# Spreading the mLSTM gate rows over 128 partitions: selector matmuls in place of a DRAM round trip with broadcast DMAs

### What does this kernel compute?

```python
bc = jnp.cumsum(lf, axis=-1)
mt = bc + jnp.maximum(m[..., None], lax.cummax(li - bc, axis=2))
log_d = bc[..., :, None] - bc[..., None, :] + li[..., None, :] - mt[..., :, None]
dmat = jnp.exp(jnp.where(tri, log_d, -jnp.inf))
inter = jnp.exp(bc + m[..., None] - mt)
sqk = jnp.einsum('bhtd,bhsd->bhts', qi, ki) * dmat
num = inter[..., None] * jnp.einsum('bhtd,bhde->bhte', qi, c) + jnp.einsum('bhts,bhse->bhte', sqk, vi)
...
decay = jnp.exp(bc[..., -1] + m - m_end)
c_new = decay[..., None, None] * c + jnp.einsum('bhsd,bhse->bhde', wk, vi)
```

### Which lines change?

The trip through DRAM and the broadcast DMAs are gone. GpSimd builds a constant `sel`, in which head h's 4x128 block has ones in row h. For each head VectorE copies its block to `sel_h`, and TensorE multiplies it with the 4-partition rows in f32, so that head h's row lands on all 128 partitions in PSUM: three matmuls of 352 columns for `m_row`, three for `i_row` and one of 16 columns for `decay`. ScalarE copies the first to `m_bc`; VectorE copies the second to `i_bc` and the third to `d_h`. TensorE waits for ScalarE's copy before it overwrites the banks, and for VectorE's copies before the score matmuls.

```diff
+        sel = sb("sel", [HEADS, HEADS, P])
...
+        sel_h = sb("sel_h", [HEADS, P])
...
-        d_all = small[:, 0:HEADS * 16].rearrange("p (h n) -> p h n", h=HEADS)
-        gate_rows = nc.dram_tensor("gate_rows", (2, HEADS, T), F32, kind="Internal").ap()
-        decays = nc.dram_tensor("decays", (HEADS, 16), F32, kind="Internal").ap()
+        d_h = sb("d_h", [P, 16])
...
# ScalarE, act_chunk
             for t in range(5):
                 tokens(t, vn)
                 yield
+            act.wait_ge(bc_t, 3 * h + 1)
+            act.activation(by3(m_bc), group(0), ACT.Copy).then_inc(bc_act, 1)
             yield
...
# TensorE, pe_chunk
+            def spread(src):
+                for g in range(3):
+                    ins = pe.matmul(ps[:, g, 0:GW], sel_h[:, :], src[:, cols(g)], start=True, stop=True)
+                ins.then_inc(bc_t, 1)
...
+            pe.wait_ge(selh_ready, h + 1)
+            spread(m_row)
             yield
             pe.wait_ge(vn_ev, 10 * h + 5)
             output_tokens(0)
             yield
+            pe.wait_ge(bc_act, h + 1)
+            spread(i_row)
+            pe.matmul(ps[:, 3, 400:416], sel_h[:, :], decay[:, :], start=True, stop=True).then_inc(bc_t, 1)
             output_tokens(1)
             yield
             output_tokens(2)
             yield
+            pe.wait_ge(bc_dve, 2 * h + 2)
...
# VectorE, dve_chunk
             dve.wait_ge(hn_done, h)
+            dve.tensor_copy(sel_h[:, :], sel[:, h, :])
...
-            dve.wait_ge(m_loaded, 16 * (h + 1))
+            dve.wait_ge(bc_act, h + 1)
             for c in range(8):
                 dve.scalar_tensor_tensor(dec[:, c * P:(c + 1) * P], m_bc[:, c * P:(c + 1) * P], a_h[:, 0, c:c + 1],
                                          dmask[:, :], ALU.subtract, ALU.max)
...
             yield
+            dve.wait_ge(bc_t, 3 * h + 3)
+            dve.tensor_copy(by3(i_bc), group(0)).then_inc(bc_dve, 1)
+            dve.tensor_copy(d_h[:, :], ps[:, 3, 400:416]).then_inc(bc_dve, 1)
+            dve.wait_ge(bc_dve, 2 * h + 2)
             yield
             yield
             dve.wait_ge(st_done, h + 1)
-            dve.wait_ge(i_loaded, 16 * (h + 2))
...
# GpSimd
+            where(sel[:, :, :], ALU.is_ge, 0.0, 0, [[-1, HEADS], [0, P]], 1)
+            where(sel[:, :, :], ALU.is_ge, 0.0, 0, [[1, HEADS], [0, P]], -1)
...
-            pool.dma_start(gate_rows[0], m_row).then_inc(m_stored, 16)
...
-            pool.dma_start(gate_rows[1], i_row).then_inc(m_stored, 16)
-            pool.dma_start(decays, decay[:, :]).then_inc(m_stored, 16)
-
-            def broadcast(h):
-                pool.dma_start(m_bc, gate_rows[0, h:h + 1, :].partition_broadcast(P)).then_inc(m_loaded, 16)
-                pool.dma_start(i_bc, gate_rows[1, h:h + 1, :].partition_broadcast(P)).then_inc(i_loaded, 16)
-            pool.wait_ge(unit_done, last_unit(QV[0][1]) + 1)
-            pool.wait_ge(m_stored, 80)
-            pool.dma_start(d_all, decays.rearrange("h n -> (h n)").rearrange("(a h n) -> a h n", a=1, h=HEADS)
-                           .partition_broadcast(P)).then_inc(i_loaded, 16)
-            broadcast(0)
...
-                    if b == 1 and h < HEADS - 1:
-                        pool.wait_ge(inter_done, NB * h + 2)
-                        pool.wait_ge(qi_ready, h + 1)
-                        broadcast(h + 1)
```

More of the change, by code:

```diff
@@ L2136, in build @@
         selh_ready = sem("selh_ready")
-        m_loaded, i_loaded = sem("m_loaded"), sem("i_loaded")
+        bc_t, bc_act, bc_dve = sem("bc_t"), sem("bc_act"), sem("bc_dve")
         kn_t, kn_ev, vn_t, vn_ev = sem("kn_t"), sem("kn_ev"), sem("vn_t"), sem("vn_ev")
@@ L2584, in next_state @@
                     dve.wait_ge(state_ready, 8 * h + c)
-                    dve.scalar_tensor_tensor(state[(c + 1) % 2], state[c % 2], d_all[:, h, c:c + 1], up, ALU.mult,
+                    dve.scalar_tensor_tensor(state[(c + 1) % 2], state[c % 2], d_h[:, c:c + 1], up, ALU.mult,
                                              ALU.add).then_inc(state_ready, 1)
@@ L2596, in batch_state @@
                 dve.wait_ge(cs_stored[b % 2], 16 * (NB // 2 * h + b // 2))
-                dve.scalar_tensor_tensor(cs_new[b % 2], cs[b % CSL], d_all[:, h, 8 + b:9 + b],
+                dve.scalar_tensor_tensor(cs_new[b % 2], cs[b % CSL], d_h[:, 8 + b:9 + b],
                                          ps[:, 2 + 2 * (b % 2):4 + 2 * (b % 2), 0:ML1], ALU.mult,
@@ L2764, in _ @@
             for t, v in ((ones, 1.0), (causal, 0.0), (dmask, 0.0), (dmask_s, 0.0),
-                         (bmask, 1.0), (smask, 0.0), (pick, 0.0), (ident_b, 0.0)):
+                         (bmask, 1.0), (sel, 1.0), (smask, 0.0), (pick, 0.0), (ident_b, 0.0)):
                 chain.mark(pool.memset(t[:], v))
@@ L2879, in _ @@
             pool.wait_ge(rows_saved, 64)
-            pool.wait_ge(m_stored, 80)
+            pool.wait_ge(m_stored, 32)
             pool.wait_ge(state_stored, 16 * HEADS)
```

### What does the profiler show before the change?

How to read it: one execution, slowest core, us unless ns; L and a number is a source line. 1 busy time by engine, 2 the same in 40 slices (tenths; PEclk the granted TensorE clock), 3 DMA queues, 4 the chain that set the end, 5 groups by cost and what they waited for, 6 DMA issues and landing times.

```text
span 2768.0 us, 49389 instructions
## 1 busy us (share of the span) xinstructions
PE 2653.5 (96%) x20145; PEld 1887.2 (68%) x20145; DVE 1253.7 (45%) x2087; ACT 1023.3 (37%) x1885; POOL 445.4 (16%) x500
## 2 busy tenths in 40 slices
PE   7999898989999999999999999999989999999997
PEld 5666565656588768886567666667646886788764
DVE  5555542425754213444653434444467441144444
ACT  4444431314443214433433232324354431234332
POOL 3000023222132002212201101010101220122121
PEclk9999999999999999999999999999999999999999
DMA  7211178671211311134435323222412112111442
GB/s 243 60 40 41 61 226 306 217 276 62 86 47 47 79 52 61 48 98 142 114 81 78 74 68 85 61 82 62 162 50 67 56 57 64 32 62 47 151 117 84
DMA packets 257516, 266.15 MB, mean 96 GB/s; under 512 B 10652, under 2 KB 217794, under 8 KB 256652
## 3 DMA queue, kind: packets, MB, share of 16 engines
q1 hardware_dynamic: 231772, 166.10, 21.6%
q0 software_dynamic: 24944, 94.79, 9.7%
q10 hardware_dynamic: 576, 2.10, 0.2%
HBM read 227.45 MB, written 35.50 MB: 95 GB/s over the span
## 4 chain that ended last, share of the span: by engine, by line
PE 88%; DVE 5%; ACT 3%; issue 2%; DMA 2%; SPq 0%; POOL 0%; DVEq 0%; ACTq 0%
PE ps L369 47%; PE ps L1106 24%; PE ps L1910 2%; PE ps L1898 1%; PE ps L1596 1%; PE ps L2470 1%; PE ps L2461 1%; PE ps L1675 1%; DMA hT<-in_cache_v 1%; PE ps L2439 1%; PE ps L2453 1%; PE ps L2419 1%; DVE arena L864 1%; DVE hT L868 1%; PE ps L1949 1%
## 5 line engine op out<-in xcount | busy, mean ns | idle before, releaser
L369 PE MATMUL ps<-u,w_split 128*128 128x352 f16 (+1 forms) x4752 | 757.2, 316 | 9.2 <-DVE arena L1560 3.8
L369 PEld LDWEIGHTS ps<-u,w_split 128*128 128x128 f16 (+1 forms) x4752 | 463.1, 99 | 263.3 <-issue 25.2
L369 PE MATMUL ps<-arena,w_split 128*128 128x352 f16 x3663 | 563.0, 314 | 3.7 <-DVE w_split L342 1.5
L369 PEld LDWEIGHTS ps<-arena,w_split 128*128 128x128 f16 x3663 | 358.0, 98 | 202.5 <-issue 10.4
L1106 PE MATMUL ps<-hT,w_split 128*128 128x264 f16 x3456 | 400.6, 276 | 3.2 <-ACT arena L1146 3.2
L1106 PEld LDWEIGHTS ps<-hT,w_split 128*128 128x128 f16 x3456 | 337.8, 98 | 54.9 <-DVE w_split L342 2.1
L342 DVE SCALAR_TENSOR_TENSOR w_split<-w_raw,w_split 128x1024 f16<-128x1024 f32 (+2 forms) x133 | 184.5, 1389 | 311.4 <-ACT w_split L326 310.9
L1106 PE MATMUL ps<-u,w_split 128*128 128x264 f16 x2592 | 303.4, 276 | 0.0
L1106 PEld LDWEIGHTS ps<-u,w_split 128*128 128x128 f16 x2592 | 253.6, 98 | 38.3
L326 ACT ACTIVATE w_split<-w_raw 128x1024 f16<-128x1024 f32 (+2 forms) x133 | 155.6, 1172 | 147.1 <-PE ps L369 99.2
L340 DVE SCALAR_TENSOR_TENSOR w_split<-arena,w_split 128x512 f16<-128x512 f32 x126 | 85.9, 724 | 103.9 <-ACT w_split L320 103.9
(11 more groups left out here) (386 smaller groups left out, 3017.7 us busy)
## 6 DMA issues: line engine op xcount, KB each, us to landing
w_raw<-in_w_down SPq DMA_DIRECT2D x58, 704.0 KB, 4.9
w_raw<-in_w_in SPq DMA_DIRECT2D x56, 512.0 KB, 7.9
arena<-in_w_gu SPq DMA_DIRECT2D x18, 1024.0 KB, 5.2
w_raw<-in_w_gu SPq DMA_DIRECT2D x18, 1024.0 KB, 5.2
hT<-in_cache_k SPq DMA_DIRECT2D x64, 256.0 KB, 4.3
hT<-in_cache_k POOLq DMA_DIRECT2D x64, 256.0 KB, 4.5
hT<-in_cache_v SPq DMA_DIRECT2D x64, 256.0 KB, 4.9
hT<-in_cache_v POOLq DMA_DIRECT2D x64, 256.0 KB, 5.4
```

Source lines behind the costliest of these rows:

```text
L369: ins = pe.matmul(ps[0:m, bank, 0:GW], split_of(v, wp)[:, k * w + col * P:k * w + col * P + m], x[:, xp, k0 + k, cols(g)], start=(k == 0 a ...
```

### How fast was the old version?

| what | value |
|---|---|
| median of 3 runs | 2768.09 us |
| time of the profiled execution | 2769.63 us |
| its span in the trace | 2768.0 us |
| mean granted TensorE clock, share of full speed | 0.987 |
| PE busy | 2653.5 us, 96% of the span |
| DVE, ACT, POOL busy | 1253.7, 1023.3, 445.4 us |
| HBM traffic | 95 GB/s over the span |
| chain that ended last, by engine | PE 88%, DVE 5%, ACT 3%, issue 2%, DMA 2% |

### What was predicted before the run?

The prediction took TensorE's instruction stream as the limit: 2768.1 us plus 7.3 us for added matmuls and 0.7 us for stalls, with nothing won from removed loads, gave 2776.1 us, range 2770.5 to 2783 us.

### Faster or slower?

Slower: a run takes 0.70% more time than it did.

The changed kernel took 2787.72 us (median of 4 runs, 2785.27 to 2789.42) against 2767.99 us before (median of 4 runs): 19.7 us more, a ratio of 1.0070 with a 95% interval of 1.0058 to 1.0083. It is slower by 0.70%: little against the whole, and well clear of the noise.

A forecast was written before the change was run, and what follows sets the result against it.

The forecast's parts named there:

- That TensorE sets the time there, and that the removed broadcasts win nothing: First two mLSTM stages: TensorE busy 130.00 and 129.24 of 130.00 us, so removing broadcast loads was counted as no gain.
- The price of an f32 matmul: TensorE, each head: six added f32 matmuls of 352 columns at 0.295 us each, 1.77 us a head.
- The 16-column matmul: TensorE, each head: one added matmul put at 0.06 us, making 1.83 us a head and 7.3 us for four.
- The clock: TensorE in the mLSTM stages was taken to run at the full granted clock; no time was added for it.
- New stalls: TensorE's new waits for ScalarE's and VectorE's copies should mostly be hidden; 0.7 us in all was allowed.
- 2 us a head if VectorE came late: VectorE late with the second copy in every head adds some 2 us each, near 2784 us; no chance of its own.
- The ways to the other side: New matmuls fill TensorE's short gaps, freed DMA brings operands sooner: most of 7.3 us back, near 2770 us.

### Why was the prediction wrong?

The main cause: the kernel became slower because the selector matmuls were added to TensorE's own stream, where it has no slack, and they cost 22.3 us in the mLSTM layer, from the gate columns to the last norm sum behind it, where 7.3 us were forecast. The 22.3 us split by the runs into 14.9 us for the f32 matmuls themselves, 5.0 us for the clock that fell, and 2.4 us for going in and out of matmuls on four rows. (A spread is the three matmuls that put one row on all partitions; each head has two, and a 16-column matmul.) The kernel took 2787.72 us, outside the forecast range of 2770.5 to 2783 us.

- **That TensorE sets the time there, and that the removed broadcasts win nothing: right.** TensorE is busy 130.00 of 130.00 us before and after in the layer's first stage, and its waits are the same in both, 2.3 us while the heads run. No trace shows a gain from the missing DMA loads.

- **The price of an f32 matmul: wrong, and the main step that failed.** The prediction read 0.59 us for two records of a 352-column f32 matmul as two matmuls of 0.295 us. They are the two records of one matmul. The trace of the kernel before shows it too: the source has 18 score matmuls for each head, and they stand there as x36. In the changed kernel 24 matmuls of 352 columns stand as x48, six records for each spread of three. With the selector padded to 128 rows, which leaves the f32 matmuls and removes the other two costs, a spread took 1.78 us and the layer 14.9 us more: four heads of 3.72 us, about twice the forecast of 1.83. The 16-column matmul, put at 0.06 us, took 0.14 us there and 0.21 us with four rows. With the rows split into f16 pairs, the same copies and the same waits, a spread fell from 1.97 to 0.99 us and the kernel to 2774.94 us. With 16 columns in place of 352 the layer took 8.1 us more than before, not 22.3. The Trainium skill's page "FP8 and Floating Point Precision", section "TensorE Precision Notes", says that true FP32 takes four passes through the array. The trace agrees in time: 0.59 us for one f32 matmul of 352 columns against 0.149 us for an f16 one (twelve in 1.79 us), though it records two entries.

- **The clock: left out.** The prediction took the full granted clock as given. Behind the second spread of three heads it fell to 0.50, that is 1.2 GHz, for about 3.4 us, and such a head cost 6.00 us where the head without the fall cost 4.32 us: 1.68 us, three times, 5.0 us. TensorE was busy throughout. With the selector padded to 128 rows no head shows the fall, at the same number of f32 matmuls and records. So it was the four rows of these f32 matmuls that made it fall; f16 matmuls on four rows, half as long, did not. The Trainium skill's page "TensorE: Matmul & The Clock Gate", section "Part 1: The HAM clock gate", says that a monitor sets the clock to full or half rate by how busy the array has been. The trace agrees on the two levels, 1.00 and 0.50; here it fell while the profile shows the engine busy, after matmuls that used 4 of its 128 rows. Why the third head escaped is open: its instructions are the same.

- **The way into four rows: left out.** With four rows the first weight load of a spread starts with its first matmul; with 128 rows it starts 0.15 us ahead, under the matmuls before. The half unit ahead of a spread took 1.89 us in place of 1.79, and the way back out takes the rest: 0.30 us for a spread, 0.60 us for a head (4.32 less 3.72), 2.4 us in all.

- **New stalls, 0.7 us allowed, or 2 us a head if VectorE came late: there were none.** ScalarE's copy takes 1.05 us and VectorE's 1.26 us. TensorE reaches the score matmuls 4.7 us after VectorE's last copy ended in the first head (1513.48 to 1518.22) and 3.1 us in the third, where the clock did not fall (1792.16 to 1795.22), so it does not wait for VectorE; its list of waits has none for ScalarE's copy either.

- **The ways to the other side did not happen.** There were no short gaps of TensorE for the new matmuls to fill; all of their time was added. The medians grew by 19.7 us, and the layer by 22.3 us in the two traces; the difference lies ahead of the layer and behind it, where runs of the kernel before alone spread over 8 us.

### What carries over to other kernels?

When the limiting engine is TensorE, a broadcast over partitions by matmul is paid in full, while a DMA broadcast that nothing waits for cost no time here (VectorE's first use of a loaded row had 0.0 us of idle time before it). Price an f32 matmul from the start of one whole matmul to the start of the next, and check the record count against the source: here one f32 matmul is two records (an f32 transpose is one), and it costs as much as four f16 ones of the same width, 0.59 us against four times 0.149 us. If it must be a selector matmul, use f16 pairs where the values allow it (2.4 us a head here in place of 4.3 to 6.0), or at least pad the selector with zero rows to 128 and stream all 128 partitions (3.7 us here).

### What did the runs show of the hardware?

TensorE's clock can fall to 1.2 GHz while the engine is busy without a gap: after two stretches of 1.9 to 2.0 us of f32 matmuls on 4 rows, 3.2 to 4.1 us of other work between them, three of four heads ran some 3.4 us at 0.50. The same stretches on 128 rows, of which 124 are zero in the selector, and stretches of 1.0 us of f16 on 4 rows, showed 1.00 throughout. The first weight load of a 4-row f32 matmul behind a 128-row one was not hidden under it: it started with its own matmul, at 1503.85 us. That of a 128-row one started 0.15 us ahead of its matmul, under the ones before.
